# State-space stage: who norms, where the norm weight is applied, and who issues the stores of the taps

**Profiler page.** How to read it: one execution, slowest core, us unless ns; L and a number is a source line. 1 busy time by engine, 2 the same in 40 slices (tenths; PEclk the granted TensorE clock), 3 DMA queues, 4 the chain that set the end, 5 groups by cost and what they waited for, 6 DMA issues and landing times. The chain is left out here.

```text
span 2271.2 us, 31409 instructions
## 1 busy us (share of the span) xinstructions
PE 1989.0 (88%) x10653; PEld 1575.6 (69%) x10653; DVE 1615.0 (71%) x1646; ACT 1247.6 (55%) x1493; POOL 369.7 (16%) x679
## 2 busy tenths in 40 slices
PE   4839999759999999998289899998499999999991
PEld 3538777548888888887177656666378888888881
DVE  8986321558888888886632277763588888888885
ACT  5424110437777777776210155554277777777772
POOL 1000000301221121111211010112122122112214
PEclk9969999869999999999589969999799999999995
DMA  3354200639999999995421010003389999999985
GB/s 97 41 52 153 84 1 1 245 101 363 378 375 371 366 369 375 374 379 229 180 57 47 29 66 1 1 1 138 131 328 350 363 376 380 380 382 389 382 321 232
DMA packets 134793, 504.64 MB, mean 222 GB/s; under 512 B 38256, under 2 KB 68272, under 8 KB 83504
## 3 DMA queue, kind: packets, MB, share of 16 engines
q1 hardware_dynamic: 116288, 469.81, 57.1%
q0 software_dynamic: 18432, 33.86, 3.9%
HBM read 488.47 MB, written 47.32 MB: 236 GB/s over the span
## 5 line engine op out<-in xcount | busy, mean ns | idle before, releaser
L1384 DVE TENSOR_TENSOR moe_lo<-moe_raw,moe_hi 128x2048 fp32r<-128x2048 f32 x378 | 860.8, 2291 | 122.0 <-ACT moe_hi L1169 121.0
L1169 ACT CAST moe_hi<-moe_raw 128x2048 fp32r<-128x2048 f32 x374 | 714.5, 1914 | 156.3 <-PE moe_ps_g L1524 77.5
L1522 PE MATMUL moe_ps_g<-moe_hi,moe_x_hi 128*128 128x512 f32 x512 | 212.8, 416 | 7.8 <-DVE moe_x_lo L1389 4.7
L1522 PE MATMUL moe_ps_y<-moe_hi,moe_h_hi 128*128 128x512 f32 x512 | 209.2, 409 | 3.7 <-DVE moe_h_lo L1400 3.7
L1523 PE MATMUL moe_ps_g<-moe_hi,moe_x_lo 128*128 128x512 f32 x512 | 206.9, 404 | 0.0
L1524 PE MATMUL moe_ps_g<-moe_lo,moe_x_hi 128*128 128x512 f32 x512 | 206.5, 403 | 0.0
L1523 PE MATMUL moe_ps_y<-moe_hi,moe_h_lo 128*128 128x512 f32 x512 | 204.3, 399 | 0.0
L1524 PE MATMUL moe_ps_y<-moe_lo,moe_h_hi 128*128 128x512 f32 x512 | 204.0, 398 | 0.0
L1524 PE MATMUL moe_ps_u<-moe_lo,moe_x_hi 128*128 128x512 f32 x512 | 203.0, 396 | 0.0
L1522 PE MATMUL moe_ps_u<-moe_hi,moe_x_hi 128*128 128x512 f32 x512 | 202.8, 396 | 0.0
L1523 PE MATMUL moe_ps_u<-moe_hi,moe_x_lo 128*128 128x512 f32 x512 | 202.8, 396 | 0.0
(11 more groups left out here) (392 smaller groups left out, 3729.5 us busy)
## 6 DMA issues: line engine op xcount, KB each, us to landing
moe_raw<-moe_w_gate SPq DMA_DIRECT2D x128, 1024.0 KB, 6.9
moe_raw<-moe_w_up SPq DMA_DIRECT2D x128, 1024.0 KB, 7.9
moe_raw<-moe_w_down SPq DMA_DIRECT2D x128, 1024.0 KB, 7.3
moe_raw<-y_dram SPq DMA_DIRECT2D x16, 1024.0 KB, 11.6
mix_r<-ssm_w_glu SPq DMA_DIRECT2D x16, 512.0 KB, 6.0
xn_dram<-moe_work SPq DMA_DIRECT2D x16, 512.0 KB, 6.7
mix_r<-x SPq DMA_DIRECT2D x8, 512.0 KB, 7.3
mix_r<-h_dram SPq DMA_DIRECT2D x16, 256.0 KB, 11.6
```

What stands on the lines that cost most here:

```text
L1169: A.copy(hi[:, slot(number, k), :], raw[:, k, :]).then_inc(hi_done, 1)
L1384: V.tensor_tensor(lo[:, slot, :], raw[:, k, :], hi[:, slot, :].bitcast(F32), ALU.subtract).then_inc(lo_done, 1)
L1522: T.matmul(out, x_h, w_h, start=first, stop=False)
```

**Starting point.**

| | us |
|---|---|
| median of 3 runs | 2271.79 |
| lowest, highest | 2270.66, 2272.17 |
| profiled execution, its own time | 2272.96 |
| its span | 2271.2 |

**Reference program.**

```python
def rmsnorm(x, g):
    y = x * lax.rsqrt(jnp.mean(x * x, axis=-1, keepdims=True) + RMS_EPS)
    return y * g

def s5_mixer(u, a_re, a_im, log_dt, b_re, b_im, c_re, c_im, d_skip, w_glu):   # u = rmsnorm(h, norm_mix[0])
    ug = u.reshape(bsz, L, 64, 16)                       # 64 groups of 16 channels
    lam = lax.complex(a_re, a_im); dt = jnp.exp(log_dt)[:, None]
    a_bar = jnp.exp(lam * dt)
    b_bar = ((a_bar - 1.0) / lam)[:, :, None] * lax.complex(b_re, b_im)
    bu = jnp.einsum('blgc,gpc->blgp', ug, b_bar)
    _, states = lax.associative_scan(combine, (a_seq, bu), axis=1)
    y = jnp.einsum('blgp,gcp->blgc', states, lax.complex(c_re, c_im)).real.reshape(bsz, L, 1024)
    z = jax.nn.gelu(y + d_skip * u)
    val, gate = jnp.split(z @ w_glu, 2, axis=-1)
    return val * jax.nn.sigmoid(gate)
```

**Change tried.** ScalarE, not VectorE, multiplies the meta tokens and the eight slices of x by `rstd`: the meta tokens and four slices once the first four sums of squares are there, the others at the end. The norm weight is no longer applied to the chunk inputs. It is spread over the partitions by one matmul with a 0/1 matrix (`pick`) made by GpSimd, and VectorE multiplies it into `b_raw` ahead of the input matrix; for the skip path GpSimd multiplies it into `d_skip`. ScalarE copies four chunk inputs out of PSUM with one instruction, not four. The loads of the input matrix go between the fourth and the fifth slice of x. The stores of the taps are issued by ScalarE behind each copy, and no longer by SyncE. Of the diff the declarations of five semaphores are left out.

```diff
--- before.py
+++ after.py
@@ -137,7 +137,7 @@
         tmp = s1[:, 5 * JC:5 * JC + J8 * L * C]
         l_raw = s1[0:J, 5 * JC:5 * JC + 3 * P].rearrange("p (q m) -> p q m", q=3)
         gd = s1[0:G, 6 * JC:6 * JC + 2 * C].rearrange("p (x c) -> p x c", x=2)
-        gw = s1[0:G, 6 * JC + 2 * C:6 * JC + 2 * C + P]
+        g_raw = s1[0:2, 7 * JC:8 * JC]
         ldt = s1[0:J, 7 * JC - 2:7 * JC]
         pr1 = s1[:, 0:4 * J * NBLK].rearrange("p (o a b) -> p o a b", o=2, b=NBLK)
         sm1 = s1[:, 4 * J * NBLK:6 * J * NBLK]
@@ -168,7 +168,6 @@
         dd = lam_w[0:C, :].rearrange("p (g c) -> p g c", c=C)
         ident = sb("ident", [P, P])
         kint = sb("kint", [P, J], I32)
-        gq = sb("gq", [P, G])
         dcol = sb("dcol", [C, G])
         halfpi = sb("halfpi", [P, 1])
         mhalf = sb("mhalf", [P, 1])
@@ -176,6 +175,7 @@
         ss = sb("ss", [P, NT])
         rstd = sb("rstd", [P, NT])
         zm = sb("zm", [P, 2, G])
+        pick = zm[0:2, :, :].rearrange("p n g -> p (n g)")
         zmt = sb("zmt", [P, C, L])
         zmr = sb("zmr", [P, CB, 2, L])
 
...
@@ -229,13 +229,16 @@
             sp.dma_start(ldt, t["ssm_log_dt"][0].rearrange("(j r) -> j r", r=2)).then_inc(lam_in, 16)
             for x, src in enumerate((t["norm_mix"][0], t["ssm_d"][0])):
                 sp.dma_start(gd[:, x, :], src.rearrange("(g c) -> g c", c=C)).then_inc(gd_in, 16)
+            sp.dma_start(g_raw.rearrange("r (j c) -> r j c", c=C), t["norm_mix"][0].rearrange("(j r c) -> r j c", r=2, c=C)
+                         ).then_inc(g_in, 16)
             sp.dma_start(xm, t["meta_tokens"]).then_inc(xm_in, 16)
             for q in range(L):
                 sp.dma_start(xs[:, q, :], t["x"][0].rearrange("(n s) d -> s n d", s=L)[L - 1 - q]).then_inc(x_in[q], 16)
-            for x, src in enumerate((t["ssm_b_re"][0], t["ssm_b_im"][0])):
-                for r in range(2):
-                    sp.dma_start(b_raw[r * S:(r + 1) * S, x],
-                                 src.rearrange("(j r) p c -> r p j c", r=2)[r]).then_inc(b_in, 16)
+                if q == 3:
+                    for x, src in enumerate((t["ssm_b_re"][0], t["ssm_b_im"][0])):
+                        for r in range(2):
+                            sp.dma_start(b_raw[r * S:(r + 1) * S, x],
+                                         src.rearrange("(j r) p c -> r p j c", r=2)[r]).then_inc(b_in, 16)
             for x, src in enumerate((t["ssm_c_re"][0], t["ssm_c_im"][0])):
                 sp.dma_start(c_raw[:, x], src.rearrange("(a g) c p -> (g c) a p", a=8)).then_inc(c_in, 16)
 
@@ -247,16 +250,12 @@
                 sp.dma_start(xm2[:, :, q, :], xm_dram.rearrange("(n s) (g c) -> s n g c", s=L, c=C)[L - 1 - q]
                              ).then_inc(xm2_in, 16)
 
-            for q in range(NH):
-                sp.wait_ge(h_copied, q + 1)
-                sp.dma_start(h_dram[:, h_groups(q), :], hbuf[:, q % HB]).then_inc(h_out[q % HB], 16)
-                if q % (NH // 2) == NH // 2 - 1:
-                    f = q // (NH // 2)
-                    gs = slice(f * G // 2, (f + 1) * G // 2)
-                    for b in range(HB):
-                        sp.wait_ge(h_out[b], 16 * (f + 1) * NH // (2 * HB))
-                    for k in range(L):
-                        sp.dma_start(tm[k * C:(k + 1) * C, gs, 0:P], h_dram[:, gs, k * C:k * C + P]).then_inc(tm_in, 16)
+            for f in range(2):
+                gs = slice(f * G // 2, (f + 1) * G // 2)
+                for b in range(HB):
+                    sp.wait_ge(h_out[b], 16 * (f + 1) * NH // (2 * HB))
+                for k in range(L):
+                    sp.dma_start(tm[k * C:(k + 1) * C, gs, 0:P], h_dram[:, gs, k * C:k * C + P]).then_inc(tm_in, 16)
 
             def load_w(q, half):
                 for v in range(2):
@@ -291,9 +290,15 @@
             nc.gpsimd.memset(mhalf[:], -0.5).then_inc(consts_set, 1)
             nc.gpsimd.memset(halfpi[:], math.pi / 2).then_inc(consts_set, 1)
             make_identity(nc, pool, ident, ident_step)
+            nc.gpsimd.memset(pick, 1.0).then_inc(pick_set, 1)
+            pool.wait_ge(pick_set, 1)
+            nc.gpsimd.affine_select(out=pick, in_=pick, compare_op=ALU.is_ge, fill=0.0, base=0, pattern=[[1, P]],
+                                    channel_multiplier=-S).then_inc(pick_set, 1)
+            pool.wait_ge(pick_set, 2)
+            nc.gpsimd.affine_select(out=pick, in_=pick, compare_op=ALU.is_ge, fill=0.0, base=S - 1, pattern=[[-1, P]],
+                                    channel_multiplier=S).then_inc(pick_set, 1)
             pool.wait_ge(gd_in, 32)
-            nc.gpsimd.tensor_copy(gw.rearrange("p (q c) -> p q c", c=C),
-                                  gd[:, 0, :].unsqueeze(1).to_broadcast([G, L, C])).then_inc(gw_set, 1)
+            nc.gpsimd.tensor_tensor(gd[:, 1, :], gd[:, 1, :], gd[:, 0, :], ALU.mult).then_inc(gw_set, 1)
             pool.wait_ge(consts_set, 2)
 
             for k, (squares, rows, cols) in enumerate(((1, N_META, slice(XT, NT)), (5, P, slice(0, 4)), (9, P, slice(4, XT)))):
@@ -311,9 +316,14 @@
         @block.scalar
         def _(act):
 
+            def norm_inputs(first):
+                act.wait_ge(rstd_done, 2 + first // 4)
+                for q in range(first, first + 4):
+                    nc.scalar.mul(xt[:, :, q, :], xs[:, q, :].rearrange("p (g c) -> p g c", c=C), rstd[:, q:q + 1]
+                                  ).then_inc(xn_done, 1)
+
             act.wait_ge(gd_t, 1)
-            nc.scalar.copy(gq[:], psr[:, 1, 0:G]).then_inc(gd_copied, 1)
-            nc.scalar.copy(dcol[:], psr[0:C, 1, G:2 * G]).then_inc(gd_copied, 1)
+            nc.scalar.copy(dcol[:], psr[0:C, 1, 0:G]).then_inc(gd_copied, 1)
             act.wait_ge(xm_in, 16)
             nc.scalar.activation(xm_sq, xm, ACT.Square, accum_out=ss[0:N_META, XT:NT]).then_inc(squares_done, 1)
             for q in range(L):
@@ -323,17 +333,18 @@
                     nc.scalar.activation(lam[:, 10, :], lam[:, 5, :], ACT.Sin, scale=0.5).then_inc(trig_done, 1)
                     nc.scalar.activation(lam[:, 11, :], lam[:, 5, :], ACT.Sin, scale=0.5,
                                          bias=halfpi[:, :]).then_inc(trig_done, 1)
+                    act.wait_ge(rstd_done, 1)
+                    nc.scalar.mul(xm, xm, rstd[0:N_META, XT:NT]).then_inc(xn_done, 1)
+                    norm_inputs(0)
                 act.wait_ge(x_in[q], 16)
                 nc.scalar.activation(sq[:, q], xs[:, q, :], ACT.Square,
                                      accum_out=ss[:, q:q + 1]).then_inc(squares_done, 1)
 
             act.wait_ge(squares_done, NT)
+            norm_inputs(4)
             for k in range(G // 4):
                 act.wait_ge(xt_done, k + 1)
-                for gi in range(4):
-                    g = 4 * k + gi
-                    last = nc.scalar.mul(uc[:, g, 2:NCH], uc_bank(k)[:, gi * P:(gi + 1) * P], gq[:, g:g + 1])
-                last.then_inc(uc_done, 1)
+                nc.scalar.copy(uc[:, 4 * k:4 * k + 4, 2:NCH], uc_bank(k).rearrange("p (g n) -> p g n", g=4)).then_inc(uc_done, 1)
                 if k == 9:
                     act.wait_ge(c_t, 1)
                     for x, (dst, sign) in enumerate(((ca_re, 1.0), (ca_ni, -1.0))):
@@ -359,6 +370,8 @@
                     act.wait_ge(h_out[q % HB], 16 * (q // HB))
                 nc.scalar.copy(hbuf[:, q % HB, :, (L - 1) * C:],
                                psr[0:C, q % 4, :].rearrange("p (g m) -> p g m", g=4)).then_inc(h_copied, 1)
+                act.wait_ge(h_copied, q + 1)
+                nc.scalar.dma_start(h_dram[:, h_groups(q), :], hbuf[:, q % HB]).then_inc(h_out[q % HB], 16)
 
             act.wait_ge(carries_done, 1)
             nc.scalar.copy(st_n[:, :, 0:(NBLK - 1) * BLK + 1:BLK], carry).then_inc(carry_set, 1)
@@ -500,14 +513,12 @@
                 cmul(pw_r[:, m + 1:2 * m + 1], pw_i[:, m + 1:2 * m + 1], pw_r[:, 1:m + 1], pw_i[:, 1:m + 1],
                      pw_r[:, m], pw_i[:, m], m)
 
-            dve.wait_ge(rstd_done, 1)
-            V.tensor_scalar(xm, xm, rstd[0:N_META, XT:NT], None, ALU.mult).then_inc(xn_done, 1)
-            for q in range(L):
-                dve.wait_ge(rstd_done, 2 + q // 4)
-                V.tensor_scalar(xt[:, :, q, :], xs[:, q, :].rearrange("p (g c) -> p g c", c=C), rstd[:, q:q + 1], None,
-                                ALU.mult).then_inc(xn_done, 1)
+            dve.wait_ge(squares_done, 1)
             dve.wait_ge(b_in, 16 * 4)
             qr, qi = (x.unsqueeze(2).to_broadcast([P, J, C]) for x in (R[14], R[15]))
+            dve.wait_ge(g_mm, 1)
+            link(V.tensor_tensor(b_raw, b_raw, psr[:, 3, :].rearrange("p (j c) -> p j c", c=C).unsqueeze(1).to_broadcast([P, 2, J, C]),
+                                 ALU.mult))
             b_re, b_im = b_raw[:, 0], b_raw[:, 1]
             bb_re, bb_im = v_re[:, :, 0, :], v_im[:, :, 0, :]
             t1 = tmp[:, 0:JC].rearrange("p (j c) -> p j c", c=C)
@@ -541,8 +552,7 @@
```

(14 more changed lines are left out.)

**Outcome.** The kernel needs nearly the same time, 0.18% less.

| | before, us | changed, us |
|---|---|---|
| median | 2273.53 | 2268.89 |
| lowest, highest | 2268.62, 2275.57 | 2265.54, 2271.60 |
| runs | 22 | 22 |
| profiled execution, its span | 2271.2 | 2267.8 |

The ratio is 0.9982, with a 95% interval of 0.9977 to 0.9988: about 4.1 us less (2.7 to 5.2 by the interval), and the interval reaches over the line of 0.2%. The medians of the same runs lie 4.6 us apart.

A forecast was written before the change was run, and what follows sets the result against it. VectorE's list was taken to bound the state-space stage, with TensorE waiting for its first state correction. 6.0 - 1.2 + 0.1 - 0.6 = 4.3 us less gave 2267.5 us, range 2265.3 to 2270.3.

The forecast's parts named there:

- What VectorE loses and gets: VectorE's list in the state-space stage: norms of meta tokens and chunk inputs off, 6.0 us; input-matrix product added, 1.2 us.
- The 0.1 us for the copy of the meta tokens' chunk inputs: VectorE's list in the state-space stage: the meta copy saves perhaps 0.1 us.
- What the start loses: Start, loads: the norm weight's small load goes ahead of x and delays VectorE behind ScalarE's sines; 0.6 us charged.
- The rest lies off the path: State-space stage, other engines: later transposes, the weight product and ScalarE's stores count little, as TensorE waits for VectorE anyway.
- Single copies win back: Chunk transposes: they start about 3 us later, behind ScalarE's norms, but single copies win that back.
- Behind 148.8 us everything should shift as one: After VectorE's first state correction, from the outputs on: all later work moves by the same amount, forecast 4.3 us.
- The strongest rival: Near 22 us: reordered loads come late, VectorE stands over 5 us, about 2273 us; chance of slower 0.06.

**Why the prediction was right, and where steps of it missed.**

The forecast was 2267.5 us (2265.3 to 2270.3), a gain of 4.3 us by VectorE's work alone; measured were 2268.89 us and a ratio of 0.9982, 4.1 us less. The main cause is shown: VectorE's list of work up to the first state correction got shorter, and TensorE waits for just that. The first products with the input matrix moved from 27.57 to 23.40 us, the first output matmul from 148.95 to 144.80 us, 4.15 us. With the norms of x put back on VectorE, and all the rest of the change kept but the order of the loads, those two came at 28.87 and 150.29 us, and the kernel took 0.14% more than the one before.

- **What VectorE loses and gets.** Forecast: 6.0 us of norms off, 1.2 us for the product that brings in the norm weight. Measured: 1.22 us for the product; put back, the norms took from 21.67 to 27.64 us, 6.0 us. Right. The 0.1 us for the copy of the meta tokens' chunk inputs did not come: it takes 0.29 us in both kernels.
- **What the start loses.** Forecast: 0.6 us, as the small load of the norm weight pushes x back. Size right, cause wrong. VectorE's first step behind the sines came 0.55 us later (15.54 for 14.99 us). But with that small load kept and the input matrix loaded behind all of x again, it came only 0.06 us later than before (15.05 us). What cost the time is the reordered loads. With them ScalarE waited 0.49 us for the fourth slice of x, which it squares ahead of the sines; its early norms can't have done it, as they stand behind the sines in its list (from 15.34 us). In the traces of four kernels with the loads reordered ScalarE waits 0.29 to 0.90 us for that slice, and VectorE's step starts at 15.23 to 16.16 us; in those of four kernels with the old order ScalarE has no such wait, and the step starts at 14.72 to 15.05 us.
- **The rest lies off the path.** Right for the kernel as changed. The stores issued by ScalarE, alone, left the time as it was (ratio 0.9998); taken out of the changed kernel they left TensorE's start at 144.50 us and the ratio at 0.9985. But the margin is thin, which I had not priced: with the norms alone moved to ScalarE, VectorE was 5.0 us ahead and TensorE's first output matmul only 0.9 us, since it waited for the taps up to 148.05 us. There the copies of taps start at 89.02 us, before at 87.67 us and in the changed kernel at 85.47 us.
- **"Single copies win back" the late chunk transposes.** In part. The transposes start 4.3 us later (forecast about 3), and at their end 3.6 us of it are left (50.62 for 47.07 us); with the norms alone moved they start only 0.6 us later, so most of it goes with the reordered loads and the early norms, which no run took apart. What gave the rest back is a wait: before, TensorE then stood 4.45 us, until VectorE had formed the meta tokens' chunk inputs, and the state updates start at 51.53 us before and at 51.40 us changed, behind 0.77 us of waiting. That short wait also brings the taps forward, by the clock, and the prediction has no term for it. Behind 4.45 us of waiting the state updates ran at 1.2 GHz up to 56.8 us, and behind 3.53 us, with the norms alone moved, up to 59.0 us; in all four traces with the whole change or all of it but the new stores they ran at 2.4 GHz from their start. With the norms alone moved it was ScalarE's copies, four a bank, that TensorE stood for, so the single copies have a part in it. This I read from the traces; no run puts the four copies back alone.
- **"Behind 148.8 us everything should shift as one"**, that is, from the first outputs on all work comes earlier by the same amount. For a single execution this step missed. In the two profiles the lead of 4.15 us shrinks to 0.83 us over the first outputs, up to VectorE's first step on their gelu (`z_lo`), and is 2.96 us again by 556 us. The cause is TensorE's clock. It stands at 1.2 GHz after 44 to 47 us of waiting, and how long it stays there behind the first output matmul differs from trace to trace: 3.4 us before, 10.8 us changed, and 5.9, 9.9, 11.0 and 12.5 us in four kernels with parts of the change. Each kernel has one trace, so whether one and the same kernel differs like this is not shown here. Kept busy up to the outputs by matmuls that nothing reads, with TensorE at 2.4 GHz from 124.0 us on, the changed kernel started its first `z_lo` at 157.52 and not 162.31 us and took 2265.85 us. That the lead comes back later I read from the timeline alone: the clock rises from its next long low at 483.5 us before and at 479.9 us changed. Over 22 runs each nothing speaks against the step on average: the ratio gives 4.1 us (2.7 to 5.2) and the medians 4.6 us, for a lead of 4.15 us.
- The Trainium skill, "TensorE: Matmul & The Clock Gate", Part 1, states that the low clock is the default, that activity releases it, and that the number of slow matmuls at a start varies from run to run of one kernel. The traces agree on the first two: TensorE comes out of its wait at 1.2 GHz, and the clock rises with TensorE at work. That the slow start lasted 3.4 to 12.5 us in traces of six kernels fits the third.
- With the second half of the stores behind SyncE's loads, ScalarE stood 19.5 us in the kernel before, and 20.7 us when they were put back into the changed one; issued by ScalarE they cost it 3.7 us at the longest, while the first half's loads still ran. The Trainium skill, "DMA: Bandwidth & Descriptors", "Queues, rings and completion order", states that SyncE and ScalarE each own a row of rings and that a DMA engine takes turns between the rows; these waits agree. They don't tell that from the order in SyncE's own list, in which the next store of taps was issued at 106.40 us, behind the loads of the first half (97.27 to 106.35 us).

The strongest rival, a VectorE that stands over 5 us for the reordered loads, did not come: it had no wait for the input matrix at 22.15 us. With the loads in the old order, and nothing changed but the norms moved to ScalarE, it waited 1.30 us, up to 22.61 us, for the last of them.

**What to carry to other kernels.**

Find the engine whose list of work is full from the load to the wait that ends last, and price a change by what that list loses; here 6.0 - 1.2 - 0.6 = 4.2 us gave the result, and the stores moved to another queue gave nothing by themselves. Then ask what stands just behind it: with only that list shortened by 5.0 us, the next arrival, the taps, ate all but 0.9 us at the start of the outputs. Where a stage starts behind a long wait of TensorE, one trace is not evidence on what follows: compare starts ahead of the clock's rise, and times over many runs.

**What the runs showed of the hardware.**

- TensorE's clock could be held at 2.4 GHz over a wait by work that nothing reads: 33 matmuls between 118.3 and 144.0 us, and outputs at 2.4 GHz at once; the median was 3.0 us under that of the changed kernel (2265.85 for 2268.89 us, taken in different runs).
- A gap of 3 us ahead of the outputs was enough to lose it: the clock fell 3.3 us behind the end of the added work, when TensorE had just started again, and stayed low for 10.2 us of busy TensorE.
- A gap ahead of the state updates mattered too. In four traces TensorE stood for 3.53 to 7.49 us ahead of them and ran them at 1.2 GHz for the first 4.2 to 6.7 us; in the other four it stood for 0.77 to 0.83 us and stayed at 2.4 GHz. ScalarE's first copy of taps came at 87.21 to 89.02 us in the former and at 85.08 to 85.99 us in the latter.
